# Folding the g2 row into the expert output rows, summing four tiles of the tail in PSUM, and moving one weight load

### Which function is being tuned?

```python
def hier_moe(xt, wg, bg, we, be, w_gate, w_up, w_down):      # 1024 tokens, 32 experts, top-2
    ...
    gates = p_g * top_p / jnp.sum(top_p, axis=-1, keepdims=True)
    ...
    def run_block(args):                                      # 128 tokens of one expert
        xblk, e = args
        return (jax.nn.silu(xblk @ w_gate[e]) * (xblk @ w_up[e])) @ w_down[e]
    ...
    return jnp.einsum('tkd,tk->td', y_assign.reshape(t_n, TOP_K, d), gates.astype(yb.dtype))

def block(...):
    ...
    x = x + g1 * (jnp.concatenate([y_rnn_l, y_conv_l], axis=-1) @ w_out)      # x1
    m_l = (rmsnorm(x, norm2_g) * (1 + sc2) + sh2).reshape(-1, d)              # m
    x = x + g2 * hier_moe(m_l, *moe_args).reshape(x.shape)
    return x, None

def reference(...):
    ...
    return rmsnorm(x, final_norm_g)                           # x is 1024 x 1024
```

### What was edited?

The g2 row is multiplied into the expert output rows as they leave PSUM: that instruction moves from ScalarE to VectorE and becomes a SCALAR_TENSOR_TENSOR, placed after `h_low`. In the tail the product with g2 is gone. Tiles 2, 3, 5 and 6 are summed in PSUM (x1 first, then both y rows) and read from there; tiles 0, 1, 4 and 7 are summed on VectorE. The 40 matmuls ahead of the tail are gone. On SyncE the load of `raw[2]` is issued after `m_set` reaches 8, with the last x1 store behind it.

```diff
@@ -39,7 +39,7 @@
 TOPK = 2
 NOVF = (TOPK * SEQ) // P
 NB = NE + NOVF + 2
-WARM = 40
+ALONE = (0, 1, 4, 7)
 NONE = 4096
 NR = 8 + NE
 BATCHES = ((0, 4), (4, 3), (7, 1))
@@ -305,9 +305,10 @@
 
         main = ctx.enter_context(nc.psum_tensor("main", [P, 2, 1024], F32))
         lat = ctx.enter_context(nc.psum_tensor("lat", [P, 2, 512], F32))
-        b6 = ctx.enter_context(nc.psum_tensor("b6", [P, 512], F32))
-        b7 = ctx.enter_context(nc.psum_tensor("b7", [P, 512], F32))
-        fin_sum = (main[:, 0, :], main[:, 1, :], lat[:].rearrange("p a n -> p (a n)"))
+        b67 = ctx.enter_context(nc.psum_tensor("b67", [P, 2, 512], F32))
+        b6, b7 = b67[:, 0, :], b67[:, 1, :]
+        fin_sum = {2: main[:, 0, :], 3: main[:, 1, :], 5: lat[:].rearrange("p a n -> p (a n)"),
+                   6: b67[:].rearrange("p a n -> p (a n)")}
 
 
         x1_d = nc.dram_tensor("x1_d", [SEQ, D], F32, kind="Internal").ap()
@@ -540,15 +541,15 @@
             first = [("g", 0), ("u", 0), ("g", 1), ("u", 1), ("d", 0), ("g", 2)]
             for c in range(1, RAW):
                 if c == 2:
-                    sp.wait_ge(S["x1_set"], NT)
-                    sp.dma_start(x1_d[P * (NT - 1):P * NT, :], x1[(NT - 1) % 2][:]).then_inc(x1_out[(NT - 1) % 2], 16)
+                    sp.wait_ge(S["m_set"], NT)
                 if c == 3:
                     sp.wait_ge(gath[0], 16)
                     sp.wait_ge(gath[1], 16)
                 if c == RAW - 1:
-                    sp.wait_ge(S["m_set"], NT)
                     sp.wait_ge(S["rexp_in"], 1)
                 sp.dma_start(raw[c][:], exp_w[first[c][0]][first[c][1]]).then_inc(raw_in[c], 16)
+                if c == 2:
+                    sp.dma_start(x1_d[P * (NT - 1):P * NT, :], x1[(NT - 1) % 2][:]).then_inc(x1_out[(NT - 1) % 2], 16)
             _, cs = plain(2)
             load_chunk(cs[1], "u", 2, True)
 
@@ -1101,17 +1102,18 @@
                         down(b, cs[2], False)
                 pe.nop()
 
-            for n in range(WARM):
-                pe.matmul(b7[:, 0:P], ones[:], ident[:], start=True, stop=True)
-            pe.wait_ge(S["moe_done_a"], 1)
-            for t in range(2, NT):
+            pe.wait_ge(S["moe_done_v"], 1)
+            for t in fin_sum:
+                pe.wait_ge(S[f"fx{t // 4}"], 16)
+                for h in range(2):
+                    pe.matmul(fin_sum[t][:, 512 * h:512 * h + 512], ident[:], fin_x[t // 4][:, t % 4, 512 * h:512 * h + 512],
+                              start=True, stop=False)
+            for t in fin_sum:
                 pe.wait_ge(fin_in[t], 16)
-                if t >= 5:
-                    pe.wait_ge(S["fmul"], t - 2)
                 for h in range(2):
                     for k in range(TOPK):
-                        mm = pe.matmul(fin_sum[t % 3][:, 512 * h:512 * h + 512], ident[:], fin_y[t][:, k, 512 * h:512 * h + 512],
-                                       start=(k == 0), stop=(k == TOPK - 1))
+                        mm = pe.matmul(fin_sum[t][:, 512 * h:512 * h + 512], ident[:], fin_y[t][:, k, 512 * h:512 * h + 512],
+                                       start=False, stop=(k == TOPK - 1))
                 mm.then_inc(S["fadd"], 1)
 
 
@@ -1337,13 +1339,6 @@
                     act.wait_ge(S["unit_used"], 2 * c_prev_down + 2)
                 act.activation(hT_hi[:].rearrange("p j n -> p (j n)"), b6[:], ACT.Copy).then_inc(S["hh_set"], 1)
 
-            def y_out(b, c_down):
-                act.wait_ge(S["unit_used"], 2 * c_down + 2)
-                act.wait_ge(S["ex_gate"], b.n + 1)
-                if not (isinstance(b.n, int) and b.n < 2):
-                    act.wait_ge(scat[b.par], 16 * b.half)
-                act.activation(y_e[b.par][:], main[:, 1, :], ACT.Copy, scale=gate_now[b.par][:]).then_inc(S["y_out"], 1)
-
             def up_units(b):
 
                 return 2 * (3 * (b.n - 1)) + 2 if not (isinstance(b.n, int) and b.n == 1) else 4
@@ -1352,8 +1347,6 @@
                 n = b.n if isinstance(b.n, int) else 99
                 if n >= 1:
                     hi(cs[1], 0)
-                if n >= 2:
-                    y_out(before(before(b)), cs[0].n - 1)
                 if n >= 1:
                     hi(cs[1], 1)
                 nxt = plain(1)[1][0]
@@ -1388,8 +1381,6 @@
             hi(LAST, 0)
             hi(LAST, 1)
             h_high(b, cs[2].n)
-            y_out(before(b), cs[2].n)
-            y_out(b, LAST.n)
             more = act.value_load(n_ovf[0:1, 0:1], min_val=0, max_val=NOVF)
             with act.Fori(0, NOVF // 2) as i:
                 with act.If(2 * i < more):
@@ -1403,14 +1394,18 @@
                         h_high(b, None)
                         hi(cs[2], 0)
                         hi(cs[2], 1)
-                        y_out(b, cs[2].n)
                 act.nop()
 
             act.activation(std[:, 15:16], eps[:], ACT.Sqrt).then_inc(S["moe_done_a"], 1)
 
             for t in range(NT):
-                act.wait_ge(S["fsum"], t + 1)
-                act.activation(fin_y[t][:, 1, :], fin_x[t // 4][:, t % 4, :], ACT.Square, accum_out=ssq[:, t:t + 1]).then_inc(S["fsq"], 1)
+                if t in ALONE:
+                    act.wait_ge(S["fsum"], ALONE.index(t) + 1)
+                    h = fin_x[t // 4][:, t % 4, :]
+                else:
+                    act.wait_ge(S["fadd"], list(fin_sum).index(t) + 1)
+                    h = fin_sum[t]
+                act.activation(fin_y[t][:, 1, :], h, ACT.Square, accum_out=ssq[:, t:t + 1]).then_inc(S["fsq"], 1)
                 act.wait_ge(S["fsq"], t + 1)
                 act.activation(std[:, t:t + 1], ssq[:, t:t + 1], ACT.Sqrt, scale=1.0 / D, bias=eps[:]).then_inc(S["fstd"], 1)
 
@@ -1961,6 +1956,14 @@
                     dve.wait_ge(S["th_done"], b.n)
                 dve.tensor_tensor(h_act[:], lat[:, 1, :], s_act[:], ALU.mult).then_inc(S["h_set"], 1)
 
+            def y_out(b, c_down):
+                dve.wait_ge(S["unit_used"], 2 * c_down + 2)
+                dve.wait_ge(S["ex_gate"], b.n + 1)
+                if not (isinstance(b.n, int) and b.n < 2):
+                    dve.wait_ge(scat[b.par], 16 * b.half)
+                dve.scalar_tensor_tensor(out=y_e[b.par][:], in0=main[:, 1, :], scalar=gate_now[b.par][:], in1=fin_rows[:, 0, :],
+                                         op0=ALU.mult, op1=ALU.mult).then_inc(S["y_out"], 1)
+
             def h_low(b):
                 dve.wait_ge(S["hh_set"], b.n + 1)
                 dve.tensor_tensor(hT_lo[:].rearrange("p j n -> p (j n)"), b6[:], hT_hi[:].rearrange("p j n -> p (j n)"),
@@ -1972,6 +1975,8 @@
                     lo(cs[1], 0)
                     lo(cs[1], 1)
                     h_low(before(b))
+                    if n >= 2:
+                        y_out(before(before(b)), cs[0].n - 1)
                     lo(cs[2], 0)
                     lo(cs[2], 1)
                 if n == 0:
@@ -1994,6 +1999,7 @@
             step(b, cs)
             overflow_sums()
             step(*plain(1))
+            dve.wait_ge(S["frow_in"], 32)
             step(*plain(2))
             with dve.Fori(0, LOOPS) as i:
                 for k in range(2):
@@ -2003,6 +2009,8 @@
             lo(LAST, 0)
             lo(LAST, 1)
             h_low(b)
+            y_out(before(b), cs[2].n)
+            y_out(b, LAST.n)
             more = dve.value_load(n_ovf[0:1, 0:1], min_val=0, max_val=NOVF)
             with dve.Fori(0, NOVF // 2) as i:
                 with dve.If(2 * i < more):
@@ -2035,35 +2043,44 @@
                         h_low(b)
                         lo(cs[2], 0)
                         lo(cs[2], 1)
+                        y_out(b, cs[2].n)
                 dve.nop()
 
-            dve.wait_ge(S["frow_in"], 32)
+            dve.memset(marks[:, 3:4], 0.0).then_inc(S["moe_done_v"], 1)
             dve.wait_ge(S["fx0"], 16)
             dve.wait_ge(S["fx1"], 16)
+
+            def total(t):
+                y, x = fin_y[t][:, 0, :], fin_x[t // 4][:, t % 4, :]
+                dve.wait_ge(fin_in[t], 16)
+                tt(y, y, fin_y[t][:, 1, :], ALU.add)
+                own.wait()
+                dve.tensor_tensor(x, x, y, ALU.add).then_inc(S["fsum"], 1)
 
             def norm(t):
                 dve.wait_ge(S["fstd"], t + 1)
                 own.did(dve.reciprocal(rstd[:, t:t + 1], std[:, t:t + 1]))
                 own.wait()
-                dve.scalar_tensor_tensor(out=fin_y[t][:, 0, :], in0=fin_x[t // 4][:, t % 4, :], scalar=rstd[:, t:t + 1],
+                if t in ALONE:
+                    dve.wait_ge(S["fsum"], ALONE.index(t) + 1)
+                    h = fin_x[t // 4][:, t % 4, :]
+                else:
+                    h = fin_sum[t]
+                dve.scalar_tensor_tensor(out=fin_y[t][:, 0, :], in0=h, scalar=rstd[:, t:t + 1],
                                          in1=fin_rows[:, 1, :], op0=ALU.mult, op1=ALU.mult).then_inc(S["fout"], 1)
 
-            for t in range(NT):
```

(29 more changed lines are left out.)

### What did one profiled run look like?

One profiled execution on the slowest core, in us unless ns is written; L12 is line 12 of the kernel. 1 busy time (PEld: TensorE's weight loads), 2 busy tenths in 40 slices (PEclk: granted clock), 3 DMA queues, 4 the chain that ended last, 5 costly groups with the idle time before them and its releaser, 6 DMA issues.

```text
span 1146.4 us, 14008 instructions
## 1 busy us (share of the span) xinstructions
PE 1074.6 (94%) x4954; PEld 854.7 (75%) x4954; DVE 892.6 (78%) x861; ACT 668.1 (58%) x603; POOL 258.4 (23%) x213
## 2 busy tenths in 40 slices
PE   5899898798999899989999999999999999999966
PEld 2467675486888788877888888888888888888852
DVE  2664777878979744666988889888898888989838
ACT  5545596671112211235877778777777777777723
POOL 0031133123322100011433232332323323233100
PEclk9899898899999999978999999999999999999988
DMA  9522112022564622269999999999999999999367
GB/s 335 180 62 73 37 37 75 20 91 74 182 222 147 257 111 111 93 235 422 408 389 370 386 374 376 381 375 391 365 388 386 372 385 372 394 383 376 135 259 280
DMA packets 73869, 295.40 MB, mean 258 GB/s; under 512 B 12678, under 2 KB 47590, under 8 KB 61543
## 3 DMA queue, kind: packets, MB, share of 16 engines
q1 hardware_dynamic: 64184, 277.58, 64.0%
q0 software_dynamic: 9504, 16.80, 3.9%
q10 hardware_dynamic: 144, 0.52, 0.1%
HBM read 283.33 MB, written 29.36 MB: 273 GB/s over the span
## 4 chain that ended last, share of the span: by engine, by line
PE 79%; DVE 8%; DMA 4%; ACT 4%; issue 2%; SPq 1%; POOL 1%; POOLq 0%; DVEq 0%; ACTq 0%
PE main L751 12%; PE main L752 12%; PE main L753 12%; PE lat L751 11%; PE lat L753 10%; PE lat L752 10%; PE main L1024 3%; PE lat L862 2%; PE b L1054 1%; PE b L907 1%; DMA m_d<-m_row 1%; DMA x_all<-in_x 1%; PE b L765 1%; DMA fin_y<-y_d 1%; DVE fin_y L2048 1%
## 5 line engine op out<-in xcount | busy, mean ns | idle before, releaser
L1717 DVE TENSOR_TENSOR w_lo<-raw,w_hi 128x2048 fp32r<-128x2048 f32 x192 | 428.9, 2288 | 57.0 <-ACT w_hi L1291 57.0
L1291 ACT ACTIVATE w_hi<-raw 128x2048 fp32r<-128x2048 f32 x192 | 356.9, 1912 | 7.9 <-PE lat L753 7.8
L751 PE MATMUL lat<-w_hi,xT_hi 128*128 128x512 f32 x512 | 207.8, 406 | 2.4 <-DVE xT_lo L1954 2.4
L753 PE MATMUL lat<-w_hi,xT_lo 128*128 128x512 f32 x512 | 201.5, 393 | 0.0
L752 PE MATMUL lat<-w_lo,xT_hi 128*128 128x512 f32 x512 | 201.4, 393 | 0.0
L751 PE MATMUL main<-h_hi,ws_hi 128*128 128x512 f32 x320 | 129.8, 406 | 4.5 <-POOL ws_lo L625 4.3
L753 PE MATMUL main<-h_hi,ws_lo 128*128 128x512 f32 x320 | 125.8, 393 | 0.0
L752 PE MATMUL main<-h_lo,ws_hi 128*128 128x512 f32 x320 | 125.7, 393 | 0.0
L751 PEld LDWEIGHTS lat<-w_hi,xT_hi 128*128 128x128 f32 x512 | 97.5, 190 | 29.7 <-DVE w_lo L1717 7.7
L753 PEld LDWEIGHTS lat<-w_hi,xT_lo 128*128 128x128 f32 x512 | 96.9, 189 | 21.6
L752 PEld LDWEIGHTS lat<-w_lo,xT_hi 128*128 128x128 f32 x512 | 97.2, 190 | 18.4
(11 more groups left out here) (287 smaller groups left out, 1688.5 us busy)
## 6 DMA issues: line engine op xcount, KB each, us to landing
raw<-in_exp_w_gate SPq DMA_DIRECT2D x32, 2048.0 KB, 10.9
raw<-in_exp_w_up SPq DMA_DIRECT2D x32, 2048.0 KB, 11.9
raw<-in_exp_w_down SPq DMA_DIRECT2D x32, 2048.0 KB, 11.4
piece<-in_ada_w SPq DMA_DIRECT2D x24, 1024.0 KB, 5.3
piece<-in_w_in SPq DMA_DIRECT2D x10, 1024.0 KB, 5.7
fin_y<-y_d SPq DMA_DIRECT2D x8, 1024.0 KB, 12.0
x_all<-in_x SPq DMA_DIRECT2D x2, 2048.0 KB, 9.8
piece<-in_w_out SPq DMA_DIRECT2D x4, 1024.0 KB, 5.8
```

Source lines behind the costliest of these rows:

```text
L751: pe.matmul(out_ap, a[0], b[0], start=first, stop=False)
L753: return pe.matmul(out_ap, a[1], b[0], start=False, stop=last)
L1291: act.activation(w_hi[k][:], raw[c.slot][:, UNIT * hf:UNIT * hf + UNIT], ACT.Copy).then_inc(S["hi_done"], 1)
L1717: dve.tensor_tensor(w_lo[k][:], raw[c.slot][:, UNIT * hf:UNIT * hf + UNIT], w_hi[k][:], ALU.subtract)\
```

### How fast was the old version?

| what | value |
|---|---|
| time, median of 3 runs | 1147.93 us (1147.03 to 1151.34) |
| time of the profiled execution | 1148.26 us |
| its span | 1146.4 us |
| TensorE matmul busy | 1074.6 us (94% of the span) |
| VectorE busy | 892.6 us (78%) |
| ScalarE busy | 668.1 us (58%) |
| mean granted TensorE clock | 0.969 |
| weight load raw1 issued; last x1 store issued; weight load raw2 issued | 487.62; 490.20; 490.56 us |
| data moved from 1104 us to the end | 12.62 MB |
| GB/s there while the DMA engines are full | about 410 |

### What happened to the run time?

Faster: a run takes 0.84% less time than it did.

The changed kernel took 1138.97 us, median of six runs (1136.40 to 1142.27), against 1148.71 us for six runs of the kernel before (1147.03 to 1151.34). The ratio is 0.9916, 95% interval 0.9893 to 0.9938: 9.7 us less, 7.1 to 12.3. On another chip the same code gave 0.9930 (0.9908 to 0.9952). The profiled execution took 1136.40 us, the shortest of the six, and its span is 1134.6 us against 1146.4.

What follows compares the result with a forecast made beforehand. The prediction took VectorE to pace the old tail, transfers nearly to bind the new one, and TensorE to limit the loop. Its terms, 8.5 - 1.3 + 2 = 9.2 us off, gave 1138.7 us, range 1134.5 to 1143 us.

Steps and rivals of the forecast that it cites:

- The tail: Tiles 2 to 7 after the loop: less VectorE work ends the last normalization about 9 us earlier; 8.5 us off, transfers nearly binding.
- The last block: Before the tail: gated rows of the last two blocks wait on VectorE, delaying the last down product; 1.3 us back.
- The loop: Expert blocks: VectorE's added 1.28 us per block falls mostly into idle time, TensorE stays the limit; zero, perhaps 0.05 us a block.
- The way to slower: In the loop: the added 1.28 us lands whole on the path in 30 blocks, 38 us back, 1177 us; slower 0.04.
- The routing: Before the first gather: the x1 store leaves the last m store's way, raw2 issued together with it; about 2 us off, at most 5.

### Why was the prediction right in time and direction, and where it was wrong?

The main cause of the outcome is that VectorE has less to do in the tail, 20.96 us in place of 32.47, without TensorE taking over as the limit: the tail fell from 41.3 to 33.4 and 33.2 us in two profiles of the changed kernel. Parts of the change don't do this. With only the g2 product gone from the tail, six tiles still going through TensorE and the 40 matmuls kept ahead of it, the tail took 38.3 us and the kernel was not measurably faster (ratio 0.9996, 0.9975 to 1.0016): TensorE's 3.43 us a tile took VectorE's place. With four tiles in PSUM, the g2 product gone too, but x1 still added by VectorE, the tail took 39.0 us. TensorE did tiles 2 and 3 there at a lowered clock, in 8.8 us in place of 7.1, but this explains little: with the whole new tail and the scaling left on ScalarE without g2, those tiles took 8.8 us too and the tail 33.8 us. The 5.2 us between 39.0 and 33.8 go with two differences: x1 summed in PSUM, four additions of 1.22 us less on VectorE, and the order on VectorE, which no longer keeps the normalization of tile 1 (1.4 us) behind the wait for tile 2. These two weren't taken apart by a run.

Point by point:

- *The tail: about 9 us less until the last normalization, 8.5 us off in all, as the transfers nearly bind.* It was 7.9 and 8.1 us. The last normalization ended 29.8 us after the first load was issued, against 38.3 before: 8.5 us. The end followed 3.6 us later in place of 3.1. The transfers came near their bound, with 0.94 of the DMA engines busy.
- *The last block, 1.3 us back, as the last down product waits for a gated row on VectorE.* From the low part of the last block's turned rows to the first load of y rows it was 1.4 and 1.7 us more. TensorE was idle for 2.65 us ahead of that product in place of 1.74. Not foreseen was that the granted clock (third figure from the end) fell in one profile of the changed kernel, where the product took 7.4 us in place of 5.7:

```profile
1087.00:1090.50 3.50, 3.50 (x9) 2.81 (x10) 0.00 (x0) 1.49 (x2) 1.18 (x2) 0.54 0.26 102
1090.50:1094.30 3.80, 3.80 (x16) 2.75 (x15) 0.00 (x0) 0.00 (x0) 0.00 (x0) 0.97 0.48 158
```

  This cost nothing in the end, since the scatter behind a late product took less time. Of six profiles with the scaling on VectorE, all with that idleness, three had the clock fallen, a scatter of 4.35 to 4.48 us and 38.6 to 38.7 us for the whole stretch; three had it up, 6.3 to 6.5 us and 38.9 to 39.1 us.
- *The loop, zero, as VectorE is idle where the 1.28 us fall.* It was 0.8 and 0.9 us less over 29 blocks. With the scaling put back on ScalarE the blocks took 520.8 us against 520.7 before, and 519.7 to 520.0 in six profiles with it on VectorE, so this small gain comes with the move; why, no run shows. The way to slower, 1.28 us on the path of each block, didn't happen. The product used the idle gap of 1.11 us whole, and there was no rest for the wait ahead of the next block's first half to take up, as the forecast had it: that wait is 0.57 us before and 0.58 after.
- *The routing, 2 us off, as the x1 store leaves the way of the last m store.* This step failed. The way from the issue of the m store to the first turned block was 16.2 us before and 16.0 to 16.4 in five profiles with the new order; with the old order put back it was 16.5. The forecast was right that the weight load raw2 would go out together with the store. The m store took 9.3 to 9.6 us in place of 10.6, about 1 us less, but the first gather behind it took 5.4 to 6.0 us in place of 4.7. Its first instruction on GpSimd took 2.4 to 2.8 us in place of 1.5; why, no run shows. The x1 store, now behind raw2, landed only 0.1 to 0.2 us after the gather had begun, so it was hardly beside it. With raw2 and the x1 store held until the m store had landed, that store took at most 3.2 us: the load beside it is the cost. The way to the first turned block was then 14.6 us. The Trainium skill (DMA: Bandwidth & Descriptors, "Queues, rings and completion order") says that each DMA engine serves its queues in turn, a packet at a time; the trace agrees, as the 0.5 MB store on a queue of its own landed 9.3 to 9.6 us after its issue, just behind the 2 MB load issued with it (9.1 to 9.5 us), against 3.2 us without that load.

The forecast was 9.2 us off a time before of 1147.93 us. The terms that the profiles show add up to 8.0 - 1.5 + 0.9 + 0 = 7.4 us. The measured gains are 9.7 us (7.1 to 12.3) and, on the other chip, 8.0 us (5.5 to 10.5). The same sum for the kernel with only the g2 product gone gives 2.4 us, and its runs gave 0.5 us (-1.8 to 2.9). So the forecast time of 1138.7 us, beside 1138.97 measured, was met in part by luck: the 2 us of the routing didn't come, and executions differ by more than that in stretches that the change doesn't touch. Up to the issue of the last m store three profiles took 490.1, 493.3 and 494.8 us. Between the first turned block and the third, eight profiles of seven kernels show either 37.4 to 37.6 us or 31.8 to 33.4 us, with the granted clock low or high at its start, and TensorE idle for 1.8 to 2.9 us or for 0 to 0.8 us just before it. The Trainium skill (TensorE: Matmul & The Clock Gate, "What's actually happening") calls the half rate the resting state, which activity lifts, and warns that the same kernel is caught by it differently from run to run; this trace agrees, with 0.97 and 0.81 for the same code in the same 22 us.

### What carries over to other kernels?

Before work is taken from an engine in a pipelined tail, work out what each of the others needs per tile, the transfers too: here the product removed alone took 3.0 us off the tail, of which 1.6 us were paid in the last block, because TensorE at 3.43 us a tile stood right behind VectorE at 3.8. A load issued in the same moment as a store on the critical path isn't behind it; to get it out of the way, wait for the landing of the store. And where a clock can differ by execution, cut the spans at common events and profile the same code twice, before a difference of a few us is given to the change.

### What did the runs show of the hardware?

A product of 128x512 float32 with the identity took 0.86 us (two records of 0.43 us, from start to start) at a granted clock of 1.00, while one of the three products of split operands in the loop, of the same shape, took 0.23 us: about a quarter. The Trainium skill (FP8 and Floating Point Precision, "TensorE Precision Notes") gives four passes for true float32; the trace agrees. So 3.43 us a tile of four such products is the cost at the high clock; with the clock at 0.50 for its first 2.7 us a tile took 5.8 us.

The 40 matmuls ahead of the tail kept the clock up for a tile that came 1.9 us after them in one kernel (1.00, 3.67 us) and not in another, after the same 1.9 us (0.66), so they are no sure means. Nor does the length of a pause decide by itself: after the same 2.65 us of idleness ahead of the last down product the clock was low in three profiles and high in three.
